# Turning attention's probabilities and queries by transposing DMAs, in a two-layer hybrid decoder step on eight cores

### Which function is being tuned?

```python
q = rope(q.reshape(B, T, N_HEADS, HEAD_DIM), pos)     # 16 heads of 64, 4 kv heads
s = einsum('bnqkgd,bnjkd->bnkgqj', q, k) * HEAD_DIM ** -0.5
s = where(mask, s, NEG)
m = maximum(s.max(-1), sink)
p = exp(s - m)
p = p / (p.sum(-1) + exp(sink - m))
o = einsum('bnkgqj,bnjkd->bnqkgd', p, v)
mix = concatenate([o, u * (W_s @ rms_norm(gelu(gv)) + b)]) @ w_out
```

### Which lines change?

In both layers the full blocks' queries are turned by one transposing DMA (`qb` to `qT`, 128x512 bf16) and their probabilities by two (`P[i]` to `PT[i]`, 128x1024 bf16 each), all issued from SyncE's queue. The TensorE transposes and the copies out of PSUM for these are no longer there; small blocks stay as they were. The order of the eight 128-wide parts of `PT[i]` changes and the values' matmuls read them with a stride. The turned second keys, which shared the bank of the turned queries, take a bank of their own in the round. Next blocks' exponentials wait for the end of the DMA that reads `P[i]`, where they waited for the transposes. SyncE's stores of the new keys are interleaved with the steps.

```diff
+TURN_P = (True, True)
+TURN_Q = (True, True)
...
         def ktr_beside(t):
-            return kv_at(t - 1) is not None and inside(t - 2) and qs[pn(t - 2)[1]] != "small"
+            return not TURN_Q[l] and kv_at(t - 1) is not None and inside(t - 2) and qs[pn(t - 2)[1]] != "small"
+
+        def by_dma(turn, n):
+            return turn[l] and qs[n] != "small"
...
-            pe.wait_ge(*at("q_Ts" if qs[n] == "small" else "q_T", (l, p, n)))
+            pe.wait_ge(*at("q_Ts" if qs[n] == "small" else "q_turned" if TURN_Q[l] else "q_T", (l, p, n)))
...
-                pe.wait_ge(*at("p_Td", (l, p, n, 0)))
-                pe.wait_ge(*at("p_T", (l, p, n, 1)))
+                pe.wait_ge(*at("p_turned0" if TURN_P[l] else "p_Td", (l, p, n, 0)))
+                pe.wait_ge(*at("p_turned1" if TURN_P[l] else "p_T", (l, p, n, 1)))
...
-                                            PT[i][:, par * 4 + kc * 2:par * 4 + kc * 2 + 2, :], start=(kc == 0),
-                                            stop=(kc == 1))
+                                            PT[i][:, par * 4 + kc:par * 4 + kc + 3:2, :], start=(kc == 0), stop=(kc == 1))
...
-                if inside(t - 2):
+                if inside(t - 2) and not by_dma(TURN_Q, pn(t - 2)[1]):
                     pe_qtr(*pn(t - 2))
...
-                if inside(t - 3):
+                if inside(t - 3) and not by_dma(TURN_P, pn(t - 3)[1]):
                     pe_ptr(*pn(t - 3))
...
-                    act.wait_ge(*at("p_tr", (l, *before(p, n), i)))
+                    act.wait_ge(*at("p_turned%d" % i if TURN_P[l] else "p_tr", (l, *before(p, n), i)))
...
-                dve.wait_ge(*at("q_tr", (l, *pn(p * nq + n - 2))))
+                old = pn(p * nq + n - 2)
+                dve.wait_ge(*at("q_turned" if by_dma(TURN_Q, old[1]) else "q_tr", (l, *old)))
...
+            def sp_turn_q(p, n):
+                sp.wait_ge(*at("q_rope", (l, p, n)))
+                if before(p, n):
+                    sp.wait_ge(*at("s_mm", (l, *before(p, n), 1)))
+                sp.dma_start(out=qT[:, :, :], in_=qb[(p * nq + n) % 2][:, :], transpose=True).then_inc(
+                    *up("q_turned", (l, p, n), 16))
+
+            def sp_turn_p(p, n):
+                for i in range(2):
+                    sp.wait_ge(*at("p_norm", (l, p, n, i)))
+                    if before(p, n):
+                        sp.wait_ge(*at("pv_mm", (l, *before(p, n))))
+                    sp.dma_start(out=PT[i][:, :, :], in_=P[i][:, :, :].rearrange("p h n -> p (h n)"),
+                                 transpose=True).then_inc(*up("p_turned%d" % i, (l, p, n, i), 16))
...
+            sp_new_keys(0)
+            for t in range(steps):
+                if l == 0 and t == 9:
+                    sp_gain()
+                if t == len(kvs) + 2:
+                    sp_new_keys(1)
+                if inside(t - 2) and by_dma(TURN_Q, pn(t - 2)[1]):
+                    sp_turn_q(*pn(t - 2))
+                if inside(t - 3) and by_dma(TURN_P, pn(t - 3)[1]):
+                    sp_turn_p(*pn(t - 3))
```

More of the change, by code:

```diff
@@ L953, in pe_ptr @@
                         for jj in range(2):
-                            k = par * 4 + kc * 2 + jj
+                            k = par * 4 + jj * 2 + kc
                             ins = pe.transpose(out=bankb[q][:, k * 128:(k + 1) * 128],
@@ L1445, in sp_gain, with sp_new_keys @@
                     *up("gain_in", l, 16))
[L1447 to L1454, removed]
+            def sp_turn_q(p, n):
[11 more added lines that the diff above has]
+                                 transpose=True).then_inc(*up("p_turned%d" % i, (l, p, n, i), 16))
+            def sp_new_keys(p):
                 n10, nsm = len(kvs) - 2, len(kvs) - 1
@@ L1464, in sp_side @@
                 sp.dma_start(out=vws_o[l, :, 127, cols], in_=vs_[4:8, :]).then_inc(*up("kv_out", (l, p), 16))
+            sp.wait_ge(*at("h_small", l))
+            if l:
+                all_kept(sp)
+                sp_gain()
+            sp_new_keys(0)
+            for t in range(steps):
+                if l == 0 and t == 9:
+                    sp_gain()
+                if t == len(kvs) + 2:
[4 more added lines that the diff above has]
+                    sp_turn_p(*pn(t - 3))
         pe_side(), act_side(), dve_side(), pool_side(), sp_side()
```

### What did one profiled run look like?

How to read it: one execution, slowest core, us unless ns; L and a number is a source line. 1 busy time by engine, 2 the same in 40 slices (tenths; PEclk the granted TensorE clock), 3 DMA queues, 4 the chain that set the end, 5 groups by cost and what they waited for, 6 DMA issues and landing times.

```text
span 3062.0 us, 60276 instructions; the slowest of 8 cores (3051.8 to 3062.0 us)
## 1 busy us (share of the span) xinstructions
PE 2911.9 (95%) x21924; PEld 1829.4 (60%) x21980; DVE 1771.0 (58%) x4519; ACT 936.3 (31%) x2057; POOL 149.5 (5%) x285
## 2 busy tenths in 40 slices
PE   3399999999999999999999999999999999999997
PEld 1255556556666666666665654666666666666664
DVE  0578854755555555555545698657455555555547
ACT  3257850441111111111113588406111111111125
POOL 0000000000000000000000000000000000000000
PEclk7599999999999999999999999999999999999998
DMA  9967789468666575767675811655864434344422
GB/s 236 172 117 119 125 177 190 76 121 146 115 119 105 103 124 100 118 104 131 103 125 124 165 31 24 128 145 103 141 120 83 81 72 82 64 77 83 76 51 111
DMA packets 53310, 343.48 MB, mean 112 GB/s; under 512 B 5624, under 2 KB 10008, under 8 KB 17184
## 3 DMA queue, kind: packets, MB, share of 16 engines
q0 software_dynamic: 40208, 286.64, 54.3%
q1 hardware_dynamic: 12816, 52.99, 5.4%
HBM read 607.30 MB, written 21.01 MB: 205 GB/s over the span
## 4 chain that ended last, share of the span: by engine, by line
PE 86%; DMA 6%; DVE 3%; ACT 2%; issue 2%; another core or an unknown queue 0%; DVEq 0%; POOL 0%; ACTq 0%; SPq 0%; POOLq 0%
PE P L1823 21%; PE P L1811 21%; PE P L1773 17%; PE P L1518 6%; PE P L1007 4%; DMA ring<-w_all 4%; PE P L873 4%; PE P L1794 3%; PE P L731 3%; PE P L325 2%; PE P L839 1%; DMA gmv<-ggf 1%; DMA xT<-x_keep 1%; PE P L955 1%; ACT Pr L1102 1%
## 5 line engine op out<-in xcount | busy, mean ns | idle before, releaser
L1486 DVE SCALAR_TENSOR_TENSOR xT<-P,modT,xT 128x386 f32<-128x386 f32 (+3 forms) x1152 | 676.2, 594 | 521.4 <-PE P L1773 374.6
L1477 ACT ACTIVATE c<-P,table_s 128x386 f32<-128x386 f32 (+2 forms) x264 | 172.4, 654 | 1209.4 <-PE P L1811 1208.5
L1773 PE MATMUL P<-gT,ring 128*128 128x386 bf16 (+1 forms) x2784 | 487.7, 317 | 0.0
L1823 PE MATMUL P<-hT,ring 128*128 128x386 bf16 (+1 forms) x2928 | 480.0, 319 | 2.1 <-DVE c L1924 2.1
L1811 PE MATMUL P<-hT,ring 128*128 128x388 bf16 (+1 forms) x2928 | 480.8, 318 | 0.0
L1823 PEld LDWEIGHTS P<-hT,ring 128*128 128x128 bf16 x2928 | 286.3, 98 | 169.7 <-issue 4.2
L1811 PEld LDWEIGHTS P<-hT,ring 128*128 128x128 bf16 x2928 | 283.8, 98 | 164.7
L1773 PEld LDWEIGHTS P<-gT,ring 128*128 128x128 bf16 x2784 | 270.6, 97 | 160.4
L1933 DVE TENSOR_TENSOR gT<-c,P 128x386 bf16<-128x386 f32 (+1 forms) x264 | 140.9, 534 | 372.3 <-PE P L1823 342.9
L296 POOL DMA_DIRECT2D ring<-w_all x211 | 112.0, 532 | 2098.3 <-PE P L1823 1106.9
L1811 PE MATMUL P<-hT,far 128*128 128x388 bf16 (+1 forms) x1296 | 213.1, 318 | 0.0
(11 more groups left out here) (203 smaller groups left out, 3111.1 us busy)
## 6 DMA issues: line engine op xcount, KB each, us to landing
ring<-w_all POOLq DMA_DIRECT2D x211, 1024.0 KB, 13.4
far<-w_all POOLq DMA_DIRECT2D x52, 1024.0 KB, 11.9
xT<-x SPq DMA_DIRECT2D x4, 2320.0 KB, 44.1
away<-w_all POOLq DMA_DIRECT2D x9, 1024.0 KB, 16.6
xT<-x SPq DMA_DIRECT2D x2, 4060.0 KB, 21.7
y<-yb SPq DMA_DIRECT2D x8, 772.0 KB, 3.4
x_keep<-xT SPq DMA_DIRECT2D x4, 1288.0 KB, 7.1
xT<-x_keep SPq DMA_DIRECT2D x1, 3605.0 KB, 31.1
```

What stands on the lines that cost most here:

```text
L1477: act.activation(out=r[:, 0:p], in_=bank[at_bank["gate", fc, ti]][:, 0:p], func=AF.Identity, bias=tab("cb", l * 44 + fc, l * 44 + fc + 1), ...
L1486: ins = dve.scalar_tensor_tensor(out=xT[:, m, xc(a):xc(a) + p], in0=bank[b][:, 0:p], scalar=modT[:, l, gate + m, 0:1], in1=xT[:, m, xc(a): ...
L1773: ins = pe.matmul(bank[b][:, 0:z - a], v[:, k, (m % 8) * 128:(m % 8 + 1) * 128], gT[g % 2][:, k, fw(a):fw(z)], start=(k == 0), stop=(k == 3))
L1823: ins = pe.matmul(bank[b][:, 0:z - a], v[:, 16 + k, :], hT[:, k, hc(a):hc(z)], start=(k == 0), stop=(k == NCH - 1))
```

### How long did it take before?

| | |
|---|---|
| median of 3 runs | 3066.08 us |
| profiled execution | 3063.17 us, span of the slowest core 3062.0 us |
| PE busy | 2911.9 us, 95% of the span |
| DVE busy | 1771.0 us, 58% |
| ACT busy | 936.3 us, 31% |
| GpSimd's DMA queue q0 | 286.64 MB, 54.3% of 16 DMA engines' span |
| SyncE's DMA queue q1 | 52.99 MB, 5.4% |
| chain that ended last | PE 86%, DMA 6%, DVE 3%, ACT 2%, issue 2% |

### Faster or slower?

Run time went up by 4.0%.

The changed kernel takes 3197.06 us (median of 4 runs) against 3066.1 us. The ratio of the two is 1.0404, with a 95% interval of 1.0352 to 1.0455: it is 4% slower, where 36 us less was forecast.

What follows compares the result with a forecast made beforehand. The prediction took TensorE to set the pace in attention: 49 us of its transposes removed, less 13 us for layer 0 waits, gave 36 us less. It forecast 3030 us, with a range of 3014 to 3085.

Steps and rivals of the forecast that it cites:

- By size I estimate about 4 us for 256 KB: it fits: Attention steps: the probabilities' 256 KB DMA lands in about 4 us, within some 7 us, about 6 in the shorter step.
- almost a step: Full attention blocks: the time the queries' transposing DMA was said to have before its result is needed.
- I take off a quarter of the gain: Layer 0 attention, DMA engines at up to 0.96: some steps wait for a late slab or turn, 13 us off 49.
- no wait was counted: Layer 1 attention, 16 full blocks: DMA engines nearly idle (share 0.15), so the deduction for waits was made for layer 0.
- 49 us of TensorE work goes away, and the time with it: Full blocks of both layers: 34 x 1.45 us of transposes leave TensorE, and what leaves its stream should leave the time.
- called slack: Attention: VectorE and ScalarE have 7 to 10 us left of 50, so removing their copies only adds slack.
- The strongest way to the other side: Both layers: slow transposing DMAs delay each step 3 us, 53 us more, 3119 us; slower by over 0.2% had chance 0.26.

### Why was the prediction wrong?

**The main cause.** The turning DMAs collide with the weight loads (slabs of 1 MB) on the same 16 DMA engines. With the slab loads of the attention stages cut to 32 of their 4096 columns, the changed kernel took 3070.86 us in place of 3197.06, and the kernel before, cut the same way, 3064.66 in place of 3066 to 3068. So the change costs 6 us without these bytes in flight and about 124 us with them. A turn of 256 KB is 1024 packets of 256 bytes, 64 for each engine. Undisturbed it lands after 3.0 us; beside slabs it took up to 41.9 us. In one stretch an engine served its packets one for one with the slabs' 8 KB packets of 0.63 us (64 of each between 1915 and 1917.5 us), which by my estimate explains landings of up to 18 us: a slab is 8 packets for each engine, so three slabs hold a turn up for 24 x 0.63 = 15 us beside its own 3.0. In the worst one, from 300 to 327 us, the mean turning packet took 251 ns in place of 21 ns, and this larger part is measured but not explained.

**"By size I estimate about 4 us for 256 KB: it fits."** This is the step that failed. The duration was scaled by bytes from a plain 512 KB load of the same queue that took 8.0 us beside slabs. The estimate is right for a turn alone, and even for the median (4.4 us), but it had to hold for the slowest ones: the next block's exponentials wait for the end of the turn, then the values, then everything in TensorE's order. In the slowest core seven waits of TensorE for probabilities come to 91 us, and four for queries, whose turn was said to have almost a step, to 35 us. Bytes are the wrong measure beside slabs: a plain transfer of 256 KB in 4 KB rows is 64 packets, a turn of 256 KB is 1024. No run changed this number by itself; what was changed is the other side. With every slab of the mixing part loaded in eight DMAs with 1 KB packets, and no byte less, the change cost 47 us, not 124.

**"I take off a quarter of the gain" for waits in layer 0.** The direction was right (layer 0, whose DMA engines were busy up to 0.96, is the bad one) and the term was mis-sized. Its 18 blocks were to gain 26 us, less 13 us of waits; with only layer 1 changed the kernel took 3098.74 us against 3068.25, so layer 0 lost the other 94 us or so, and the waits there cost over 110 us, not 13. Layer 1, for which no wait was counted, was to gain 23 us and lost some 30, although its engines were mostly idle (share 0.15 in the row that was read). The mean share hid that slabs and caches are asked for just as a turn starts: at 1846 us, in the kernel with the attention's other slabs cut to 32 columns, one such slab and one pair of turns took 24 us each.

**What was not counted: the clock.** TensorE did nothing from 299 to 328 us, and the granted clock was 0.50, the lower of the two levels of 1.2 and 2.4 GHz, from 305 to 332 us; by 335 us it was 1.00 again. The eight matmuls of the values that ended this wait took 1.07 us, and 0.63 us in a step without one. The changed kernel with and without the attention's slabs runs the same matmuls, yet its slowest core is busy for 2921.1 against 2880.1 us (over the eight cores the difference is 7 to 46 us). The 132 us between the two spans (3200.1 and 3068.3 us) are 41 us of slower matmuls and 91 us of standing still. TensorE's waits for turns account for the latter: 126 us with the slabs, 36 us without them.

**"49 us of TensorE work goes away, and the time with it."** The work went: with the attention's slabs cut, TensorE was busy for 2880.1 us in the changed kernel and 2917.3 in the kernel before, 37 us less, at a mean granted clock of 0.975 against 0.980, which by my estimate (half a per cent of 2900 us) covers the other 12 us. The time did not follow one for one. Undisturbed steps shrank from 12.31 to 11.13 us in layer 0 and from 11.42 to 10.72 us in layer 1, not by 1.45 us. In layer 1 TensorE then waited for VectorE's rope of the queries (12 waits, 10.3 us, against 6 and 1.6 us), on an engine that was called slack because it had 7 us of 50 left. At about 1 us a step, 34 steps would be worth some 30 us by this estimate. Three waits beside the loads that were left whole, 36 us in all, are enough to take it back, so that even without the attention's slabs the change was no gain (3070.86 against 3064.66 us).

**The strongest way to the other side** was named as a transposing DMA slower than a plain one of its size, in every step, 3119 us. The wait was the right one (through the exponentials), but alone a turn is not slow, most steps are not delayed at all, and TensorE's eleven waits for turns range from 0.6 to 29 us. It is a tail, not a rate, which is why 3 us a step fell short.

**What is left open.** Between 300 and 327 us the two queues moved 48 GB/s and a turning packet took 251 ns, while turns that found two slabs already under way only waited for them, one packet for one. Why the engines hold each other up so far in the first case isn't shown. A run with every other load also out of the way, which would show the pure gain, wasn't made.

### What carries over to other kernels?

Before moving work onto a DMA, count its packets for each engine, and those of whatever else is in flight. Where the two are served one for one, as in one stretch here, each short packet can wait for a long one, up to the smaller of the two counts. By the estimate above that made 5 us for each 1 MB slab, and it was too low for the tail: the slowest turn took more than twice the 18 us that three slabs would give. Compare that with the deadline of the single buffers behind it; bytes and the median landing say nothing of the slowest one. An engine in order, such as TensorE here, pays for the tail, and pays again in granted clock. Before counting removed work as time, look at how soon the next engine would be late.

### What did the runs show of the hardware?

- Turning alone is quick and consistent: 2.4 us for 128 KB and 3.0 us for 256 KB at the least, on this queue, with packets of 256 bytes; with the attention's slabs cut to 32 columns the medians are 2.6 and 3.1 us. The second 128 KB cost 0.6 us, which is 218 GB/s. The Trainium skill, page "Advanced Engine Details and Errata", section "X-Bar Transpose (TRN2)", expects 350 to 400 GB/s and transposes as fast as plain transfers. The bandwidth measured here is lower and decides; a plain transfer of the same size was not timed alone.
- Two DMA streams can cost each other more than their sum. A slab took 35.0 us where the median was 10.3 us in the kernel before (190 to 400 us), and the two turns issued ahead of it 32.3 us on average where they take 3.0 us alone. The DMA engines were occupied throughout and moved 48 GB/s from 300 to 327 us.
- The delay comes in single packets: from 300 to 327 us two thirds of the turning packets took less than 50 ns and three in ten took over 300 ns, most near 0.62 or 1.25 us.
- Loading the mixing part's slabs in 1 KB packets cost the kernel before only 0.5% (3085.55 against 3069.03 us), with 105,728 packets in that queue in place of 40,208.
